# Reordering the attention passes of a fused two-block kernel: masks first into the banks, scores in three products a head

## The edit

Masks and scores of a pair are separate functions now. The mask product opens a bank and writes it (start=True), and scores are added to it, in three products of 128 columns a head where two of 128 and 256 stood. A pass of TensorE is ordered: the filling products, transposes of pair i-1, masks of pair i+1, weighing of pair i-2, scores of pair i+1. In the second block the masks of a pair are likewise written ahead of its scores, for the last pair also ahead of the weighing of the first.

```diff
--- before.py
+++ after.py
@@ -598,27 +598,31 @@
                 r = slice(HD * (h % 2), HD * (h % 2) + HD)
                 return tile[r, blk, a:b]
 
+            def masks(p):
+
+                pair = (2 * p, 2 * p + 1)
+                if p == 0:
+                    pe.wait_ge(mask_set, 1)
+                for u in pair:
+                    bank = ps.open(pe, "score", f"s.{u}")
+                    diagonal = bank[:, 0:TRI].rearrange("p (b c) -> p b c", b=3)[:, 0:3:2, :]
+                    pe.matmul(diagonal, lhsT=MASK[:, 0, :], rhs=MASK[:, 1, :].unsqueeze(1).to_broadcast([P, 2, P]),
+                              start=True, stop=False)
+                    if units[u]["mask"] == "window":
+                        pe.matmul(bank[:, P:S], lhsT=MASK[:, 0, :], rhs=MASK[:, 2, :], start=False, stop=False)
+
             def scores(p):
                 pair = (2 * p, 2 * p + 1)
-                banks = [ps.open(pe, "score", f"s.{u}") for u in pair]
-                for t in range(NT):
+                banks = [tiles[ps.uses[f"s.{u}"][0]] for u in pair]
+                for t, lo, hi in ((0, 0, P), (1, P, S), (1, S, TRI)):
                     for u, bank in zip(pair, banks):
                         x = units[u]
                         q, k = x["q"], x["k"]
                         kb = q // 2 if k is None else k
-                        out_ = bank[:, 0:P] if t == 0 else bank[:, P:TRI]
-                        pe.matmul(out_, lhsT=half_of(q, QT, q // 2, t * P, (t + 1) * P),
-                                  rhs=half_of(q, KT, kb, 0, (t + 1) * P), start=(t == 0), stop=False)
-                if p == 0:
-                    pe.wait_ge(mask_set, 1)
-                for u, bank in zip(pair, banks):
-                    window = units[u]["mask"] == "window"
-                    diagonal = bank[:, 0:TRI].rearrange("p (b c) -> p b c", b=3)[:, 0:3:2, :]
-                    mm = pe.matmul(diagonal, lhsT=MASK[:, 0, :], rhs=MASK[:, 1, :].unsqueeze(1).to_broadcast([P, 2, P]),
-                                   start=False, stop=not window)
-                    if window:
-                        mm = pe.matmul(bank[:, P:S], lhsT=MASK[:, 0, :], rhs=MASK[:, 2, :], start=False, stop=True)
-                    ps.fill(mm, f"s.{u}")
+                        mm = pe.matmul(bank[:, lo:hi], lhsT=half_of(q, QT, q // 2, t * P, (t + 1) * P),
+                                       rhs=half_of(q, KT, kb, lo - t * P, hi - t * P), start=False, stop=(hi == TRI))
+                        if hi == TRI:
+                            ps.fill(mm, f"s.{u}")
 
             def probs_turn(p):
                 for u in (2 * p, 2 * p + 1):
@@ -664,14 +668,17 @@
                     ps.wait_drained(pe, use)
 
             def attention(layer, extra, after={}):
+
                 a, b = spans[layer]
+                masks(a)
+                scores(a)
                 for i in range(a, b + 2):
-                    if layer == 1 and i - a == KB // 2:
-                        second_half()
-                    if i < b:
-                        scores(i)
                     for what in extra.get(i - a, ()):
                         what()
+                    if a <= i - 1 < b:
+                        probs_turn(i - 1)
+                    if i + 1 < b:
+                        masks(i + 1)
                     if layer == 1 and i - 2 - a == KB // 2:
                         for t in range(NT):
                             ps.wait_drained(pe, f"v1_1.{t}")
@@ -679,8 +686,10 @@
                         weigh(i - 2, layer)
                     for what in after.get(i - a, ()):
                         what()
-                    if a <= i - 1 < b:
-                        probs_turn(i - 1)
+                    if layer == 1 and i + 1 - a == KB // 2:
+                        second_half()
+                    if i + 1 < b:
+                        scores(i + 1)
 
             def output(layer):
 
@@ -868,22 +877,26 @@
             for name in ("scx", "scg", "sbg"):
                 by_features(name, 0)
                 by_features(name, 1)
+            def stick_masks(p):
+
+                pe.wait_ge(mask_set, 2)
+                for h in (2 * p, 2 * p + 1):
+                    bank = ps.open(pe, ("score", "turn")[p % 2], f"z.{h}")
+                    diagonal = bank[:, 0:TRI].rearrange("p (b c) -> p b c", b=3)[:, 0:3:2, :]
+                    pe.matmul(diagonal, lhsT=MASK[:, 0, :], rhs=MASK[:, 1, :].unsqueeze(1).to_broadcast([P, 2, P]),
+                              start=True, stop=False)
+
             def stick_scores(p):
 
                 pair = (2 * p, 2 * p + 1)
-                banks = [ps.open(pe, ("score", "turn")[p % 2], f"z.{h}") for h in pair]
+                banks = [tiles[ps.uses[f"z.{h}"][0]] for h in pair]
                 assert twins[stick_twin(p)] is twins[ps.uses[f"z.{2 * p}"][0] // 2]
-                for a, n in ((0, S), (P, P)):
+                for lo, k, q in ((0, 0, 0), (P, 0, P), (S, P, P)):
                     for h, bank in zip(pair, banks):
-                        out_ = bank[:, 0:S] if a == 0 else bank[:, S:TRI]
-                        pe.matmul(out_, lhsT=half_of(h, KT, h // 2, a, a + P), rhs=half_of(h, QT, h // 2, a, a + n),
-                                  start=(a == 0), stop=False)
-                pe.wait_ge(mask_set, 2)
-                for h, bank in zip(pair, banks):
-                    diagonal = bank[:, 0:TRI].rearrange("p (b c) -> p b c", b=3)[:, 0:3:2, :]
-                    mm = pe.matmul(diagonal, lhsT=MASK[:, 0, :], rhs=MASK[:, 1, :].unsqueeze(1).to_broadcast([P, 2, P]),
-                                   start=False, stop=True)
-                    ps.fill(mm, f"z.{h}")
+                        mm = pe.matmul(bank[:, lo:lo + P], lhsT=half_of(h, KT, h // 2, k, k + P),
+                                       rhs=half_of(h, QT, h // 2, q, q + P), start=False, stop=(lo == S))
+                        if lo == S:
+                            ps.fill(mm, f"z.{h}")
 
             def stick_rest(p):
 
@@ -918,6 +931,7 @@
                 if g == 5:
                     for use in ("q2.0.T", "q2.1.T", "k2.0.T", "k2.1.T"):
                         ps.wait_drained(pe, use)
+                    stick_masks(0)
                     stick_scores(0)
                     pe.wait_ge(conv_done, 1)
                     for t in range(NT):
@@ -931,18 +945,21 @@
 
             conv = lambda j: branch("sco", j, (SVH, SVL), 2)
             conf = lambda j: branch("cfo", j, (LNYH, LNYL), 4)
+            stick_masks(1)
             stick_scores(1)
             conv(0)
             pe.wait_ge(late_got, 16)
             stick_rest(0)
             norm_back()
             conv(1)
+            stick_masks(2)
             stick_scores(2)
             conv(2)
             stick_rest(1)
             conv(3)
             for t in range(NT):
                 ps.wait_drained(pe, f"v2.{t}")
+            stick_masks(3)
             stick_weigh(0)
             stick_scores(3)
             stick_rest(2)
```

## What the kernel has to compute

```python
def masked_softmax(s, mask, sink=None):
    s = jnp.where(mask, s, -jnp.inf)
    m = jnp.max(s, axis=-1, keepdims=True)
    ...
    e = jnp.where(mask, jnp.exp(s - m), 0.0)
    den = jnp.sum(e, axis=-1, keepdims=True)
    ...
    return e / jnp.where(den > 0, den, 1.0)

# layer 0 (windowed), one head:
sc = jnp.einsum('bgrnqd,bgnkd->bgrnqk', qb, kb).astype(jnp.float32) * (HEAD_DIM ** -0.5)
p = masked_softmax(sc, mask, sk)
o = jnp.einsum('bgrnqk,bgnkd->bgrnqd', p.astype(v.dtype), vb)

# second block, one head:
z = jnp.einsum("bhqd,bhkd->bhqk", qi, k, preferred_element_type=jnp.float32) * scale
log_1m_beta = jnp.where(causal, -jax.nn.softplus(z), 0.0)
rest = lax.cumsum(log_1m_beta, axis=log_1m_beta.ndim - 1, reverse=True) - log_1m_beta
attn = jnp.where(causal, jnp.exp(jax.nn.log_sigmoid(z) + rest), 0.0)
```

## Where the time went without the edit

| | |
|---|---|
| time, median of 3 | 782.97 us (780.21 to 785.24) |
| profiled execution | 781.85 us, span 780.1 us |
| TensorE (PE) busy | 744.3 us, 95% of the span |
| VectorE (DVE) busy | 497.2 us, 64% |
| ScalarE (ACT) busy | 380.1 us, 49% |
| granted TensorE clock, mean | 0.996 |

### One profiled run, no edit

One profiled execution on the slowest core, in us unless ns is written; L12 is line 12 of the kernel. 1 busy time (PEld: TensorE's weight loads), 2 busy tenths in 40 slices (PEclk: granted clock), 3 DMA queues, 4 the chain that ended last, 5 costly groups with the idle time before them and its releaser, 6 DMA issues.

```text
span 780.1 us, 12156 instructions
## 1 busy us (share of the span) xinstructions
PE 744.3 (95%) x5010; PEld 637.4 (82%) x5010; DVE 497.2 (64%) x677; ACT 380.1 (49%) x571; POOL 27.7 (4%) x42
## 2 busy tenths in 40 slices
PE   4779999999899999998999999999999999999998
PEld 1567887468788778787999999999887999999886
DVE  1375767764865666776759999756865655455431
ACT  2463466653444656554543354498443643444320
POOL 3000000100000000003000000000000000000000
PEclk9899999999999999999999999999999999999999
DMA  9992645861547354423745455431534653554611
GB/s 365 386 339 80 273 160 216 319 279 51 192 160 279 132 189 159 163 102 124 270 162 206 174 190 189 173 125 60 210 139 185 213 206 142 197 216 145 234 55 54
DMA packets 21894, 146.50 MB, mean 188 GB/s; under 512 B 2588, under 2 KB 2716, under 8 KB 5328
## 3 DMA queue, kind: packets, MB, share of 16 engines
q1 hardware_dynamic: 20736, 142.32, 49.3%
q0 software_dynamic: 832, 2.37, 1.0%
q10 hardware_dynamic: 272, 1.05, 0.3%
HBM read 144.68 MB, written 1.05 MB: 187 GB/s over the span
## 4 chain that ended last, share of the span: by engine, by line
PE 81%; DVE 8%; issue 3%; ACT 3%; DMA 3%; POOL 2%; POOLq 0%; DVEq 0%; SPq 0%; ACTq 0%
PE banks L438 23%; PE banks L440 22%; PE banks L439 22%; DVE WL L1607 4%; PE banks L522 3%; PE banks L546 3%; DMA RAW<-in_weights_dram 2%; PE banks L610 2%; PE banks L649 1%; ACT WH L1128 1%; PE banks L617 1%; POOL RS L1107 1%; DMA CST<-in_consts_dram 1%; PE banks L561 0%; PE banks L705 0%
## 5 line engine op out<-in xcount | busy, mean ns | idle before, releaser
L1607 DVE TENSOR_TENSOR WL<-RAW,WH 128x2048 fp32r<-128x2048 f32 x107 | 242.9, 2279 | 67.6 <-ACT WH L1128 67.1
L1128 ACT ACTIVATE WH<-RAW 128x2048 fp32r<-128x2048 f32 x107 | 203.3, 1905 | 98.8 <-PE banks L440 69.8
L438 PE MATMUL banks<-HH,WH 128*128 128x256 f32 x768 | 218.0, 284 | 2.1 <-DVE WL L1607 2.1
L439 PE MATMUL banks<-HL,WH 128*128 128x256 f32 x768 | 217.3, 283 | 0.0
L440 PE MATMUL banks<-HH,WL 128*128 128x256 f32 x768 | 217.3, 283 | 0.0
L438 PEld LDWEIGHTS banks<-HH,WH 128*128 128x128 f32 x768 | 147.3, 192 | 2.8 <-DVE WL L1607 2.7
L439 PEld LDWEIGHTS banks<-HL,WH 128*128 128x128 f32 x768 | 147.4, 192 | 0.1
L440 PEld LDWEIGHTS banks<-HH,WL 128*128 128x128 f32 x768 | 147.3, 192 | 0.0
L438 PE MATMUL banks<-WH,HH 128*128 128x512 f32 (+1 forms) x336 | 134.3, 400 | 7.4 <-DVE HL L1666 4.4
L440 PE MATMUL banks<-WH,HL 128*128 128x512 f32 (+1 forms) x336 | 131.4, 391 | 0.0
L439 PE MATMUL banks<-WL,HH 128*128 128x512 f32 (+1 forms) x336 | 131.3, 391 | 0.0
(11 more groups left out here) (275 smaller groups left out, 856.8 us busy)
## 6 DMA issues: line engine op xcount, KB each, us to landing
RAW<-in_weights_dram SPq DMA_DIRECT2D x114, 1024.0 KB, 4.9
BIG<-in_weights_dram SPq DMA_DIRECT2D x6, 1024.0 KB, 5.9
ROTS<-in_weights_dram SPq DMA_DIRECT2D x4, 1024.0 KB, 7.2
PROBS<-in_weights_dram SPq DMA_DIRECT2D x2, 1024.0 KB, 8.8
RAW<-in_weights_dram SPq DMA_DIRECT2D x2, 816.0 KB, 7.0
GATE<-in_weights_dram SPq DMA_DIRECT2D x3, 512.0 KB, 8.3
X<-in_x_dram ACTq DMA_DIRECT2D x1, 1024.0 KB, 6.0
QT<-in_weights_dram SPq DMA_DIRECT2D x1, 1024.0 KB, 13.8
```

Of the source, the lines that this page charges most:

```text
L438: pe.matmul(out_, lhsT=w[0], rhs=x[0], start=start, stop=False, **more)
L439: pe.matmul(out_, lhsT=w[0], rhs=x[1], start=False, stop=False, **more)
L1128: do(act.activation(WH[:, s % SPLIT_RING, 0:kb * width], RAW[:, slot[n] % RAW_RING, 0:kb * width], ACT.Copy), high_done)
L1607: do(dve.tensor_tensor(WL[:, s % SPLIT_RING, w], RAW[:, slot[n] % RAW_RING, w], WH[:, s % SPLIT_RING, w], ALU.subtract), low_done)
```

## Forecast, written ahead of the run

The prediction took TensorE to bound the kernel, busy for 744.3 of 780.1 us. It summed -3 (shape change), +2 (added loads) and +4.6 (waits) to about +3.5 us, so 786 us, range 779.5 to 791.5.

## Measured

Run time went up by 0.82%.

The changed kernel takes 789.09 us (median of 9 runs, 785.05 to 790.83) against 781.36 us before, measured beside it: a ratio of 1.0082, 95% interval 1.0057 to 1.0107. That is 6.4 us slower by the ratio; the two medians are 7.7 us apart. The time lies in the forecast's range of 779.5 to 791.5 us, and its side was right; its sum, +3.5 us, was little more than half of the measured change.

The account below looks back on a forecast made before the run.

Parts of the forecast that it names:

- TensorE is the bound, and the larger price is the wait for VectorE's weighting: Layer 0 passes: transposes, now first, wait about 0.7 us in five passes and 1.1 us in one, 4.6 us.
- Passes with a projection, and all of layer 1, have products long enough: In these passes the filling products last long enough, so no wait for VectorE's weighting was added to the sum.
- One change of array shape fewer, 0.1 to 0.3 us a pass: Masks behind full-array transposes, weighing next to scores: saves 2 to 6 us over 20 passes, taken as 3.
- The added loads cost 2 us: Twelve short score and weighing records cost up to 0.2 us a pair; 24 pairs, half hidden, 2 us.
- The forecast way to the faster side: Shape change gains the whole 0.33 us in 20 passes, added loads hide fully: about 780 us with the waits, slightly faster.

## Looking back

### Why the change made it slower, and the prediction against it

**The main cause is the order of weighing and transposes.** With weighing put back ahead of the transposes in every pass, and the masks first and the third score product kept, the kernel took 780.66 us, no slower than before; with the new order alone it took 789.97 us, as slow as the whole change. Six of the twenty passes, those of layer 0 filled only by a conditioning row or the gate rows, carry nearly all of it: with weighing ahead of the transposes in these six alone, the kernel took 783.08 us, and the ratio to before fell from 1.0082 to 1.0004. In such a pass TensorE's filling product ends at 151.47 us, VectorE finishes the probabilities at 152.14 us, and the transposes start at 152.28 us, 0.80 us idle. The weighing, which needs nothing of the current pass, had covered that time.

The prediction was 786 us, +3.5 us: one change of array shape fewer in a pass (-3), weights loaded again (+2), and waits (+4.6).

- *TensorE is the bound, and the larger price is the wait for VectorE's weighting.* Right. It forecast 0.7 us in five passes and 1.1 in one, 4.6 us. The trace after shows five waits of about 0.8 us and one of 0.17; the wait rose from 0.8 to 4.2 us, by 3.4. The short one stands where the clock was at half and stretched the conditioning products over most of the wait. With the new order alone and the full clock in that pass it rose to 5.7 us, by 4.9, close to the forecast.
- *Passes with a projection, and all of layer 1, have products long enough.* This step failed. It looked at VectorE's weighting only. The transposes also need a free bank, and when transposes of keys or of compressed probabilities come right before those of the attention probabilities, ScalarE has not copied the bank out. Weighing between them had hidden part of that too. The wait for the keys' copy grew from 0.4 to 1.7 us, in layer 1 for the most part; it was 1.7 us in each of the three kernels with the new order there and 0.4 us with weighing put back in every pass. The sum lacked these 1.3 us. The wait for the compressed probabilities' copy grew from 0.9 to 1.6 us, but the order makes that only together with ScalarE's timing: it was 1.1 us with the order alone, and 0.9 us with weighing put back in the six short passes, to which this pass does not belong. ScalarE's split of a weight piece, which goes ahead of the copy, began 0.74 us after the pass's first product in the changed kernel and 0.23 and 0.11 us after it in these two. With weighing put back in every pass it began 0.75 us after, and the wait was 0.6 us.
- *One change of array shape fewer, 0.1 to 0.3 us a pass.* The gain was there, but in another place than the one it was priced by. The masks' slot, the time from their start to the next group's, fell only from 0.44 to 0.41 us when the 0.33 us gap ahead of their load went. The transposes' slot fell from 0.77 to 0.60 us. It was 0.60 to 0.64 us with weighing ahead of the transposes again, and 0.77 us in the new order without the masks behind the transposes. So the masks behind the transposes give it; weighing next to scores gives little (a slot of 0.80 us against 0.84). In one place a part is given back: a projection in layer 1 that took 5.49 us behind masks took 5.62 us behind the scores.
- *The added loads cost 2 us.* Too high: the scores of a pair take 0.87 us in twelve short records and took 0.85 us in eight, 0.02 us more. Over 24 pairs that is 0.5 us.
- *The clock.* The sum had no term for it. The profiled execution had three stretches at half clock that the one before had not, and one made 1.34 us. At mean clocks of 0.989 and 0.993 the kernels differ by 4.2 and 5.1 us; the measured 6.4 us hold the clock's share as well. That the new waits bring the low clock about is not shown: a run of before has it too, at 785 us, and the first and the third of the three stretches follow waits that before has at nearly the same length (1.52 us against 1.47, 2.35 against 2.33).

The forecast way to the faster side, the shape's gain at its full 0.33 us with loads fully hidden, came nearly true for the loads alone. It failed on the gain's size, as with weighing put back in every pass the kernel was 1.8 us faster than before by the medians, which is not told from no change, and not the 6.6 us of 20 such gaps. It failed also on the waits, which were larger than the sum had them.

### What to carry to other kernels

Where an in-order engine is the bound, an item that needs nothing new is worth most between a producer's release and the item that waits for it: before moving it, take for each pass the end of the filling work and the time at which the next input is ready, and do so for banks that must come free as for data. A reorder can hold a gain and a loss that are separable; try the halves alone. Here the masks behind the transposes shortened their slot with no wait, and the moved weighing made all of the loss.

### What the runs showed of the hardware

- TensorE's granted clock was 0.50 in three stretches between 107 and 214 us of the changed kernel, with the engine busy for 3.40, 3.23 and 3.40 of 3.40 us in them. Shortly ahead of each it had stood, for 1.52, 1.39 and 2.35 us. The Trainium skill, TensorE: Matmul & The Clock Gate, Part 1, tells of two levels, 1.2 and 2.4 GHz. The trace agrees, with 0.50 in these stretches and 1.00 in those between them.
- A load of full-height weights (128 rows) behind half-height products (64 rows) came after a gap: 0.33 us for the masks behind score products of 256 columns, and 0.12 us (154.84 to 154.96 us) for the conditioning weights behind score products of 128 columns in the changed kernel. Behind full-height transposes the masks' load had none. The Trainium skill, TensorE: Matmul & The Clock Gate, Part 3 (The mechanism), says that a weight load is pulled ahead of running products when its row group does not conflict or it goes to the background buffer. The trace agrees for transposes and masks, where the masks' load starts at 152.85 us and the transposes' record ends at 153.13 us. Which of the two ways it was, no run here shows.
- Splitting a 256-column product of half height into two of 128 columns, with the weights loaded again, cost 0.02 us for a pair of heads.
